# Joining the mixer's first token half by blocks of its own order, with part of the additions on GpSimd, and three output tiles moved ahead of the second gated unit

## What was changed

The norm ahead of `win(5, 0)` takes x in the mixer's order of tokens (`x_in`), so its block 0 needs only the mixer's block 0; the result goes back through the same view. In the join behind `glu(0)` VectorE still scales every row, but adds only the even rows, and GpSimd adds the odd ones. The join goes block by block rather than row by row: block 0, five rows of block 1, the products `t` of block 0, the rest of block 1, its `t`. `win(5, 0)` begins with four weight tiles on block 0, then the same four on block 1. Three tiles of the second matrix, rather than one, stand ahead of `glu(1)`, and five behind it. Output of half 0 is stored in rows of 1024 tokens after block 1. The plans of all engines are woven anew to fit (their tables are left out).

```diff
@@ -22,6 +22,8 @@
 
 OPENING = ((0, 0), (1, 0), (2, 0), (0, 1), (1, 1), (3, 0), (2, 1), (3, 1))
 
+JOINED = ((0, 0), (1, 0), (2, 0), (3, 0), (0, 1), (1, 1), (2, 1), (3, 1))
+
 LAST = ((0, 512, 4), (512, 256, 5), (768, 256, 6))
 WINDOWS = (2, 4, 8, 16)
 
...
@@ -149,7 +152,7 @@
             + [("v", 0), ("v", 1), ("u", 0), ("u", 1), ("p", 0), ("p", 1)]
             + win(2, 0, 0, 11) + four("about", 1) + win(2, 0, 11) + wout(2, 0) + win(2, 1) + wout(2, 1)
             + win(3, 0) + wout(3, 0) + win(3, 1, 0, 9) + four("ssmin", 0) + win(3, 1, 9) + wout(3, 1)
-            + eight("glu", 0) + four("ssmin", 1) + win(5, 0) + wout(5, 0, 0, 1) + eight("glu", 1) + wout(5, 0, 1) + win(5, 1))
+            + eight("glu", 0) + four("ssmin", 1) + win(5, 0) + wout(5, 0, 0, 3) + eight("glu", 1) + wout(5, 0, 3) + win(5, 1))
 
 
 RING = ring_order()
@@ -191,7 +194,9 @@
 
     out = []
     for s, p in JOINS + [(5, 1)]:
-        lo = 1 if (s, p) in CHAINED else 0
+        lo = {(5, 0): 3}.get((s, p), 1 if (s, p) in CHAINED else 0)
+        if (s, p) == (4, 1):
+            out += [(5, 0, nn, j) for j in (1, 2) for nn in range(2)]
         if (s, p) == (1, 0):
             out += [(s, p, nn, j) for nn in range(2) for j in range(8)]
         elif (s, p) == (5, 1):
@@ -276,7 +281,7 @@
         mm, pre_sum, post_sum, small_mm = count("mm"), count("pre_sum"), count("post_sum"), count("small_mm")
         ev, an, sm_act, q_act = count("evicted"), count("norm_act"), count("small_act"), count("q_act")
         gt, vn, vs, vm = count("gated"), count("norm_dve"), count("small_dve"), count("mods")
-        ga = count("added")
+        ga, gx = count("added"), count("added_x")
 
         ld = lambda name: count(name, 16)
         ring = [ld("ring%d" % i) for i in range(NRING)]
...
@@ -322,6 +327,8 @@
         coefc = lambda s, k, n=1: CST.f(o_coef + (s * 8 + k) * 4, [[1, n]])
         x_at = lambda k, t, n=512: X.f((t // HS) * 32768 + k * 4096 + (t % HS) * 4, [[1, n]])
         hbuf = lambda s, p: (HA, HB)[p] if s < 2 else (HB, HA)[p]
+
+        x_in = lambda s, p, k, nn: X.f(k * 4096 + nn * 16, [[8, 128], [1, 4]]) if (s, p) == (5, 0) else x_at(k, p * HS + nn * 512)
         h_at = lambda s, p, k, t, n=512: hbuf(s, p).b(k * 2048 + t * 2, [[1, n]])
 
         ybuf = lambda s, p: {(1, 0): U, (4, 0): U, (4, 1): X}.get((s, p), Y)
...
@@ -332,7 +339,7 @@
         rb = lambda key, off, n=128: R.b(SLOT[key] * 4096 + off * 2, [[1, n]])
         acc_at = lambda s, p, nn: R.f(16384 + nn * 2048, [[1, 512]]) if (s, p) == (5, 0) else RS.f(nn * 2048, [[1, 512]])
         sq_at = lambda s, p, nn, j, n=512: SQ.b(SQ_AT[s, p, nn, j] % 2 * 1024, [[1, n]])
-        pre_sq = lambda s, p, nn, k: U.b(36864 + k * 1024, [[1, 512]]) if (s, p, nn) == (0, 0, 1) else RS.b(6144 + (nn if s == 5 else k % 2) * 1024, [[1, 512]])
+        pre_sq = lambda s, p, nn, k: U.b(36864 + k * 1024, [[1, 512]]) if (s, p, nn) == (0, 0, 1) else RS.b(6144 + (nn if (s, p) == (5, 1) else k % 2) * 1024, [[1, 512]])
         post_r = lambda nn: RS.f(nn * 2048, [[1, 512]])
         pre_r = lambda nn: RS.f(4096 + nn * 2048, [[1, 512]])
         ada_at = lambda i: X.f(32768 + i * 4096, [[1, 1024]]) if i < 8 else U.f((i - 8) * 4096, [[1, 1024]])
...
@@ -382,6 +389,10 @@
         k_at = lambda g2, n: HB.b(o_k + 224 + g2 * 480, [[480, 4], [1, n]], 0, 16)
 
 
+        def x_done(s, p, nn, k):
+
+            return (gx if (s, p) == (4, 0) and k % 2 else vn, ("px", s, p, nn, k))
+
         def h_done(s, p, nn, k):
             return (vn, ("hd", k)) if (s, p, nn) == (2, 0, 0) and k % 2 else (an, ("h", s, p, nn, k))
 
...
@@ -409,7 +420,7 @@
             if (s, p) == (0, 0):
                 return ev, "cond silu"
             s0, p0 = JOINS[JOINS.index((s, p)) - 1]
-            return vn, ("px", s0, p0, nn, 7)
+            return vn, ("py", s0, p0, nn, 7)
 
 
         def tensor(e):
...
@@ -617,10 +628,12 @@
                 yield from wout(3, 1)
                 yield from glu(0)
                 yield from ssm_in(1)
-                yield from win(5, 0)
-                yield from wout(5, 0, range(1))
+                for i, (m, nn) in enumerate(JOINED):
+                    yield from win_tile(5, 0, m, nn, i % 2 * 2)
+                yield from win(5, 0, 4)
+                yield from wout(5, 0, range(3))
                 yield from glu(1)
-                yield from wout(5, 0, range(1, 8))
+                yield from wout(5, 0, range(3, 8))
                 yield from win(5, 1)
                 yield from wout_last()
 
...
@@ -651,13 +664,12 @@
                 return [(an, ("ln", s0, p0, nn))]
 
             def norm_sums():
-                for s, p in PRES[:10]:
+                for s, p in PRES[:11]:
                     for nn in range(2):
                         yield from pre_sums(s, p, nn)
-                for s, p in PRES[10:]:
-                    for k in range(8):
-                        for nn in range(2):
-                            yield from pre_sums(s, p, nn, (k,))
+                for k in range(8):
+                    for nn in range(2):
+                        yield from pre_sums(5, 1, nn, (k,))
 
             def post_tile(s, p, nn, j, bank, n=512):
                 if j < 6 and (s, p) in CHAINED:
...
@@ -1004,19 +1018,19 @@
                     if s == 0:
                         w.wait_ge(l_x[p * 2 + nn], ("x", p * 2 + nn))
                     else:
-                        w.wait_ge(vn, ("px", s - 1, p, 1 if s == 5 else nn, k))
+                        w.wait_ge(*x_done(s - 1, p, 1 if (s, p) == (5, 1) else nn, k))
                     if (s, p, nn) == (0, 0, 1):
                         w.wait_ge(ev, ("u",) + (0, 0) + OPENING[1])
-                    elif s == 5 and k:
+                    elif (s, p) == (5, 1) and k:
                         w.wait_ge(pre_sum, (s, p, nn, k - 1))
-                    elif s < 5 and k >= 2:
+                    elif (s, p) != (5, 1) and k >= 2:
                         w.wait_ge(pre_sum, (s, p, nn, k - 2))
-                    elif s < 5 and nn:
+                    elif (s, p) != (5, 1) and nn:
                         w.wait_ge(pre_sum, (s, p, 0, 6 + k))
                     elif (s, p) != (0, 0):
                         s0, p0 = PRES[PRES.index((s, p)) - 1]
                         w.wait_ge(vn, ("t", s0, p0, 1, 7))
-                    e.activation(out=pre_sq(s, p, nn, k), in_=x_at(k, p * HS + nn * 512), func=AF.Square).then_inc(*an(("q", s, p, nn, k)))
+                    e.activation(out=pre_sq(s, p, nn, k), in_=x_in(s, p, k, nn), func=AF.Square).then_inc(*an(("q", s, p, nn, k)))
                     yield
 
             def x_scale(s, p, nn):
...
@@ -1060,7 +1074,7 @@
                 yield
 
             def x_norm(s, p):
-                if s == 5:
+                if (s, p) == (5, 1):
                     for k in range(8):
                         for nn in range(2):
                             yield from x_squares(s, p, nn, (k,))
@@ -1072,9 +1086,11 @@
                 yield from x_squares(s, p, 0)
                 yield from x_squares(s, p, 1, range(2))
                 yield from x_scale(s, p, 0)
+                if s == 5:
+                    yield from scaled(s, p, 0)
                 yield from x_squares(s, p, 1, range(2, 8))
                 yield from x_scale(s, p, 1)
-                for nn in range(2):
+                for nn in range(s == 5, 2):
                     yield from scaled(s, p, nn)
 
             def norms():
...
@@ -1270,10 +1288,12 @@
                     if s == 4:
                         x = X.f(p * 32768 + k * 4096 + t // 128 * 4, [[1, 4], [8, 128]])
                         y = ybuf(s, p).f(k * 4096 + t * 4, [[128, 4], [1, 128]])
+                        if p == 0 and k % 2:
+                            continue
                         if p == 0:
                             w.wait_ge(l_rel[k], ("rel", 1, k))
                     else:
-                        x = x_at(k, p * HS + t, n)
+                        x = x_in(s, p, k, nn) if (s, p) == (5, 0) else x_at(k, p * HS + t, n)
                         for event in x_there(s, p, k):
                             w.wait_ge(*event)
                     e.tensor_tensor(out=x, in0=x, in1=y, op=ALU.add).then_inc(*vn(("px", s, p, nn, k)))
@@ -1286,9 +1306,10 @@
             def times_scale(s, p, nn):
                 for k in range(8):
                     w.wait_ge(an, ("r", s, p, nn))
+                    w.wait_ge(*x_done(s - 1, p, nn, k)) if (s, p) == (5, 0) else None
                     for event in t_free(s, p, nn, k):
                         w.wait_ge(*event)
-                    e.tensor_tensor(out=t_at(s, p, k, nn), in0=x_at(k, p * HS + nn * 512), in1=pre_r(nn), op=ALU.mult).then_inc(*vn(("t", s, p, nn, k)))
+                    e.tensor_tensor(out=t_at(s, p, k, nn), in0=x_in(s, p, k, nn), in1=pre_r(nn), op=ALU.mult).then_inc(*vn(("t", s, p, nn, k)))
                     yield
 
             def odd_inputs():
@@ -1308,7 +1329,7 @@
 
```

(102 more changed lines are left out.)

## What the kernel has to compute

```python
def sublayer(x, fn, mod_k, g_pre, g_post, res_weight):
    shift, scale, gate = mod_k[:, 0, None, :], mod_k[:, 1, None, :], mod_k[:, 2, None, :]
    h = rmsnorm(x, g_pre) * (1.0 + scale) + shift
    y = rmsnorm(fn(h), g_post)
    return x + res_weight * gate * y

def swiglu(h, w_in, w_out):
    a, b = jnp.split(h @ w_in, 2, axis=-1)
    return (jax.nn.silu(a) * b) @ w_out

# sub-layer 4: s5_mixer, a scan over the sequence, then
    g = jax.nn.gelu(y).astype(u.dtype)
    a, b = jnp.split(g @ w_glu, 2, axis=-1)
    return a * jax.nn.sigmoid(b)
```

## The kernel as it stood

| | |
|---|---|
| time, median of 3 runs | 2451.04 us (2448.33 to 2677.96) |
| profiled execution | 2451.47 us, span of its slowest core 2449.6 us |
| busy share of the span | PE 94%, DVE 53%, ACT 40%, GpSimd 14% |
| chain that ended last | PE 78%, DVE 9%, issue 4%, DMA 4% |
| `glu(0)` (L577), first and last matmul | 1754.5 and 1818.6 us |
| `ssm_in(1)` (L561), last matmuls | 1850.98 us, then sums only |
| `win(5, 0)` (L427) | first matmul 1866.07 us |
| `glu(1)` (L577), first and last matmul | 2066.7 and 2126.1 us |
| GpSimd addition 128x512 f32 (L1814) | 1319 ns, mean of 85 |
| PE busy in 1830 to 1850, 1850 to 1870, 1870 to 1890 us | 18.69, 7.25, 18.54 us |

### Profiler output for the unedited kernel

How to read it: one execution, slowest core, us unless ns; L and a number is a source line. 1 busy time by engine, 2 the same in 40 slices (tenths; PEclk the granted TensorE clock), 3 DMA queues, 4 the chain that set the end, 5 groups by cost and what they waited for, 6 DMA issues and landing times.

```text
span 2449.6 us, 33912 instructions; the slowest of 8 cores (2432.3 to 2449.6 us)
## 1 busy us (share of the span) xinstructions
PE 2311.0 (94%) x11137; PEld 1065.5 (43%) x11353; DVE 1287.8 (53%) x2371; ACT 980.8 (40%) x1539; POOL 340.1 (14%) x468
## 2 busy tenths in 40 slices
PE   2899999999889999999999999999997999999997
PEld 0355444444334444444444444444442444444446
DVE  4498364235776462743283236388356873365115
ACT  3534344142683551541162126252475463343111
POOL 0000211022000003100400130002100000331112
PEclk9999999999899999999999999999998999999999
...
GB/s 243 158 154 161 149 134 159 158 103 110 155 52 111 131 123 136 127 132 127 140 121 133 127 137 176 165 104 120 114 142 191 111 114 120 62 129 178 99 61 75
DMA packets 143643, 320.90 MB, mean 131 GB/s; under 512 B 54113, under 2 KB 56545, under 8 KB 143474
## 3 DMA queue, kind: packets, MB, share of 16 engines
...
## 4 chain that ended last, share of the span: by engine, by line
PE 78%; DVE 9%; issue 4%; DMA 4%; SPq 3%; ACT 3%; DVEq 0%; POOL 0%; ACTq 0%; another core or an unknown queue 0%; POOLq 0%
PE ps L427 44%; PE ps L451 16%; PE ps L577 4%; DVE xT_sb L1379 2%; PE ps L473 2%; PE ps L545 2%; DVE xT_sb L1279 2%; PE ps L561 2%; PE ps L633 1%; PE ps L491 1%; DMA ring<-win_r 1%; PE ps L515 1%; PE ps L794 1%; PE ps L503 1%; DVE HB L1379 1%
## 5 line engine op out<-in xcount | busy, mean ns | idle before, releaser
L427 PE MATMUL ps<-HA,ring 128*128 128x512 bf16 x2755 | 625.4, 382 | 38.8 <-DMA ring<-win_r 23.7
L427 PE MATMUL ps<-HB,ring 128*128 128x512 bf16 x2756 | 627.0, 382 | 16.2 <-ACT HB L1046 7.8
L451 PE MATMUL ps<-Ureg,ring 128*128 128x512 bf16 x2408 | 541.8, 380 | 7.8 <-DVE sqt L1219 1.9
L1206 DVE TENSOR_TENSOR Ureg<-ps,Ureg 128x512 bf16<-128x512 f32 x352 | 242.7, 690 | 486.8 <-PE ps L427 473.2
L846 ACT ACTIVATE Ureg<-ps 128x512 bf16<-128x512 f32 x352 | 209.0, 596 | 593.6 <-PE ps L427 592.5
L427 PEld LDWEIGHTS ps<-HA,ring 128*128 128x128 bf16 x2816 | 274.5, 98 | 370.6 <-issue 48.4
L427 PEld LDWEIGHTS ps<-HB,ring 128*128 128x128 bf16 x2816 | 275.0, 98 | 349.2 <-issue 28.3
L451 PEld LDWEIGHTS ps<-Ureg,ring 128*128 128x128 bf16 x2464 | 240.7, 98 | 295.6 <-issue 9.9
L1760 POOL DMA_DIRECT2D ring<-win_r x176 | 93.9, 533 | 1154.8 <-PE ps L427 943.5
L870 ACT ACTIVATE Yreg<-ps 128x512 f32<-128x512 f32 x112 | 66.7, 596 | 352.2 <-PE ps L451 338.7
L1219 DVE TENSOR_TENSOR sqt<-ps,Yreg 128x512 bf16<-128x512 f32 x98 | 67.6, 690 | 251.5 <-ACT Yreg L870 248.2
...
## 6 DMA issues: line engine op xcount, KB each, us to landing
...
ring<-ada_r SPq DMA_DIRECT2D x128, 512.0 KB, 4.5
ring<-wout_r POOLq DMA_DIRECT2D x112, 352.0 KB, 5.2
...
```

The lines of the kernel that those rows point to most:

```text
L427: i = e.matmul(PS(bank), rb(("win", s, p, m), k * 256 + which * 128), h_at(s, p, k, nn * 512), start=(k == 0), stop=(k == 7))
L451: i = e.matmul(PS(base + nn), rb(key, kk * 128), u_at(m, nn), start=(m == 0), stop=(m == NM - 1))
L1206: e.tensor_tensor(out=u_at(m, nn), in0=PS(bank), in1=u_at(m, nn), op=ALU.mult).then_inc(*gt(("gate", s, p, m, nn)))
```

## Timing with the edit

New time over old: 1.0029, so close to no change.

| | before | after |
|---|---|---|
| time, median of 7 runs each | 2451.65 us | 2459.35 us |
| profiled execution | 2451.47 us, span 2449.6 us (core 0) | 2459.49 us, span 2458.0 us (core 6) |
| ratio of after to before, 95% interval | | 1.0029 (1.0018 to 1.0041) |

The change makes the kernel slower by 0.3%, about 7 us, where 18.5 us less were forecast. Some runs of every kernel are some per cent longer because the cores of one die show a lower clock; the ratios, and the medians given with the experiments, leave them out.

What follows compares the result with a forecast made beforehand. TensorE was taken to bound the kernel almost everywhere, VectorE only at the stretch the change acts on. Gains of 16 us at the join and 2.5 us at the second gated unit sum to 18.5 us: 2432 us, range 2421 to 2446.

Steps and rivals of the forecast that it cites:

- 16 us gained at the join of half 0: Join of half 0: about 19 us lost there by TensorE, 3 us stall remaining with the change, so 16 us gained.
- 2.5 us at the second gated unit: Second gated unit: its input already landed when TensorE comes, saving the 2 to 3 us lost before; 2.5 in the sum.
- The join of half 0 holds TensorE up, and going by blocks lets it start earlier: Join of half 0: first t waited until 1864.12 because the norm's block 0 needed both mixer blocks; about 19 us lost.
- half clock: Join of half 0, before the change: after the first t at 1864.12, TensorE runs at half clock until steady at 1878.56.
- Block 0 is scaled and added in 10.5 us with GpSimd's additions beside it, t starts at 1847: Join, block 0: eight scalings, four additions on VectorE; x ready at about 1842, root at 1844.5, t from 1847 to 1853.
- The remaining stall is 3 us, 16 us are gained: Join: block 0's four tiles occupy TensorE to about 1868, block 1's h is ready at about 1867; 3 us stall left.
- VectorE leaves x 8 us earlier, so the scan's output lands at 2063: Ahead of the second gated unit: scan's last load lands at about 2063 instead of 2071.1, as VectorE leaves x earlier.
- TensorE finds the data there and saves 2 to 3 us: Second gated unit: TensorE, 16 us earlier but with two more tiles (19 us) ahead, comes at about 2069 and needn't wait.
- The second join stays hidden behind five tiles, just: Behind the second gated unit: about 60 us of work remain instead of 79; the second join needs about 50.
- My named way to the slow side: GpSimd's additions slow or slowing VectorE, ring loads held back, second join not fitting behind five tiles: 2456 us; no separate chance.

## Looking back

### Why the prediction was wrong

I forecast 2432 us (2421 to 2446): 16 us gained at the join of half 0 and 2.5 us at the second gated unit. Measured were 2459.35 us, ratio 1.0029. The main cause of the slowdown is in no term of that sum. The fixed orders of the engines were woven anew also ahead of the join, the forecast put that at nothing without a reason, and the new order of the first block of the scan of half 0 costs 10 us.

TensorE's loss (its time beyond the price of its work) up to the first gated unit is 17.0 us after and 7.2 before. With all orders up to the end of that scan put back, everything else of the change kept, the ratio to the kernel before was 0.9990 (0.9963 to 1.0017). With the orders put back only up to the end of the scan's first block it was 0.9985 (0.9972 to 0.9997). The kernel before with the new first orders alone took 1.0061 (1.0037 to 1.0086) of its time.

The mechanism: from a block's last input product on TensorE to its first output product the work of the other engines takes 38.8 us, 33 of them the scan on VectorE and 4 the rounding on ScalarE behind it. Into that time the new order puts 35 dense steps of TensorE (four matmuls each), with some small products 31.5 us of work, where the old one had 44 steps and 39.3 us. So TensorE waits 3.06 and 1.79 us and runs at a granted clock of 0.83 and 0.66 in two stretches of 10 us that had 1.00.

That alone does not make the forecast wrong: without this loss the kernel was still not 18.5 us faster (that would be a ratio of 0.9925). By the stages of the trace, forecast and measurement lie 27.6 us apart: 9.8 us are the new first orders, 14.8 us the join with what stands between the two gated units, where 16 us were forecast and 1.2 came, and 3.0 us the gated unit, which lost 0.5 us more where 2.5 less were forecast.

Point by point:

- *The join of half 0 holds TensorE up, and going by blocks lets it start earlier.* Right in kind. The first product t came 25.9 us behind the first scaling in place of 35.4, and the loss from the join up to the fifth weight tile of the last SwiGLU fell from 20.3 to 15.1 us. What the forecast read as half clock there was at first the pace of h: the first eight matmuls came 0.70 us apart, and only those behind them 0.43.
- *Block 0 is scaled and added in 10.5 us with GpSimd's additions beside it, t starts at 1847.* Within the sum this step failed first. The 10.5 us end at 1839; the t at 1847 stands on 18 us from the first scaling, with GpSimd's additions free. But VectorE stands still while GpSimd adds: its additions took 2.15 us in place of 1.09, its scalings up to 2.10 in place of 0.75. Six additions of GpSimd, 1.5 us each, stand ahead of the first t and make 9 us, and VectorE's own 13 scalings and 7 additions are 17.4 us: 26.4 us, against 25.9 measured. With all additions on VectorE the first t came after 24.6 us, so GpSimd's help made the join slightly longer. The Trainium skill, "SBUF — State Buffer", "Who interferes with whom", states that a VectorE instruction with two SBUF inputs and a GpSimd instruction that reads SBUF exclude each other for the whole instruction; by that rule this is what the rows should look like, and the trace agrees (0.95 us from the end of GpSimd's addition to the end of VectorE's, against 1.09 us for one undisturbed).
- *The remaining stall is 3 us, 16 us are gained.* Failed: up to the fifth tile TensorE's loss fell by 7.0 us (1.8 of them ahead of the join). The first t was 8 us later than forecast. Block 1's first t came 45.8 us behind the first scaling (40.2 before), TensorE waited for its h at 1888 to 1892, and the first four tiles on block 1 lost 3.9 us where they had lost nothing. Behind the fifth tile 5.8 us went back, 3.9 of them in the scan of half 1, by the same mechanism as the main cause: 41 dense steps in place of 46 stand between its first block's inputs and outputs, and TensorE waited 1.94 us at 1945. Net, the join and what follows brought about 1 us.
- *VectorE leaves x 8 us earlier, so the scan's output lands at 2063.* Wrong in sign. VectorE's last t came 51.3 us behind the first scaling, 44.4 before, and on the clock the last load of the gated unit's input was issued 26 us later (medians 2079.6 and 2053.3). In the trace TensorE's own order set that time: the scan's last output products stand 18 dense steps, some 15 us, further behind the start of the last SwiGLU (188 for 170), and TensorE came to them without a wait. The rest is loss on the way there. The rounded scan stood ready only 1.4 us earlier, so both engines' orders put it late. Whether VectorE leaving x earlier would have allowed the old place is open.
- *TensorE finds the data there and saves 2 to 3 us.* It did not: it waited 2.7 us for these loads, 2.5 before. The three tiles did fill a wait, though. With one tile in their place and the scan's new order kept TensorE lost 9.3 us more ahead of and in the gated unit.
- *The second join stays hidden behind five tiles, just.* Its stall is 8.1 us before and after, so the five tiles cost nothing. My named way to the slow side had three parts. This one did not happen, and TensorE waited for no ring load in the stretch either. GpSimd slowing VectorE did happen, and is worth 2 to 3 us of loss (45.5 us with the first orders put back, 42.9 with the additions on VectorE as well). That the time came out near the 2456 us named there is luck: the cause was another.

What stays open: the kernel before with the new first orders lost 7.3 us more around its gated unit than it does without them, which I had not forecast; the times do not settle whether the additions on VectorE make the kernel faster; and no run has the order of the scan of half 1 put back in the kernel after.
